# Diagonal scores packed side by side, one attention norm moved beside a down projection, output projections moved behind the values, the first pooling split anew

### What does this kernel compute?

```python
D_MODEL, BATCH, SEQ, N_HEADS, HEAD_DIM, V_DIM, D_FF = 1024, 16, 2048, 8, 64, 128, 2816
POOL_WINDOWS = (2, 4, 8, 16)

def multiscale_pool(h, w_pool, scale):
    # channel group g: mean over the last POOL_WINDOWS[g] positions minus the token,
    # then a (256, 256) linear map per group and a scale per channel
    ...

def conv_ffn(h, w_up, conv_w, conv_b, w_down):
    u = causal_dwconv(h @ w_up, conv_w, conv_b)          # 3 taps
    a, g = jnp.split(u, 2, axis=-1)
    return (jax.nn.silu(g) * a) @ w_down

def diff_attention(h, wq, lam, subln_g, wo, k, v, lam_init):
    # per head two causal softmaxes (two queries, two keys), one value of width 128
    attn = p[:, 0] - lam_full * p[:, 1]
    o = rmsnorm(attn @ v, subln_g) * (1.0 - lam_init)
    return o @ wo

def reference(x, ...):
    x = x + multiscale_pool(rmsnorm(x, norm_g[0, 0]), pool_w[0], pool_scale[0])
    x = x + conv_ffn(rmsnorm(x, norm_g[0, 1]), w_up[0], conv_w[0], conv_b[0], w_down[0])
    k, v = split(rmsnorm(x, kv_norm) @ w_kv)
    x = x + diff_attention(rmsnorm(x, norm_g[1, 0]), wq[0], lam[0], subln_g[0], wo[0], k, v, lam_init)
    x = x + conv_ffn(rmsnorm(x, norm_g[1, 1]), w_up[1], conv_w[1], conv_b[1], w_down[1])
    return rmsnorm(x, final_norm)
```

### Which lines change?

Four things are changed.

- Diagonal units: the second key tile's scores leave out 128 queries that are wholly masked and are written right behind the first's, so that one unit is 896 or 384 columns wide instead of 1024 or 512. Exponential, masks and values follow this layout.
- Tile 1's attention norm is taken out of tile 0's stream of units. Its squares, sums and roots are made beside the down projection of the feed-forward part before, as tile 0's already are; its first 8 scaled chunks are written during tile 0's value projections and the other 8 in tile 0's attention. For that the two H buffers change parts in tile 1.
- In tiles 1 and 2 the output projection of the tile before comes behind the values: column block 0 ahead of the first two units of scores, blocks 1 to 7 behind them. The values use PSUM banks 0 to 3 there.
- First pooling: one of DVE's three window sums goes to POOL; the first normed tile is made by ACT (gain) and POOL (root) instead of DVE; the first feed-forward matmuls wait for each chunk of the two tiles instead of for the last.

A product of 4 columns on DVE is also written in another form. The diff, with little context and without the declarations:

```diff
@@ -84,9 +84,11 @@
         ITEMS += [(kind, _s, _t, n) for kind in "kq" for n in range(4)]
-        if _t:
+        if _t == 3:
             ITEMS += [("o", _s, _t - 1, n) for n in range(4)]
         ITEMS += [("v", _s, _t, n) for n in range(4)]
+        if _t in (1, 2):
+            ITEMS += [("o", _s, _t - 1, n) for n in range(4)]
     ITEMS += [("up", _s, 1, 0, i) for i in range(6)] + [("o", _s, 3, n) for n in range(4)]
@@ -95,7 +97,7 @@
 FIRST = {}
-FIRST_VECTOR = [(0, 7), (1, 7), (1, 6)]
+FIRST_VECTOR = [(0, 7), (1, 7)]
 for _n, (_t, _c) in enumerate((t, c) for t in range(2) for c in ORDER if (t, c) not in FIRST_VECTOR):
@@ -110,7 +112,7 @@
-    extra = {3 if t == 0 else 2: ("a", s, t + 1)} if t < 3 else {2: ("f", 1, s, 0), 4: ("f", 1, s, 1)}
+    extra = ({2: ("a", s, t + 1)} if t else {}) if t < 3 else {2: ("f", 1, s, 0), 4: ("f", 1, s, 1)}
     units = []
@@ -124,6 +126,16 @@
+def kv_half(t):
+
+    return int(t == 1)
+
+
+def late(t):
+
+    return t in (1, 2)
+
+
 def pools(s, l, sti):
@@ -138,7 +150,7 @@
     if l == 0:
-        return [("a", s, 0)]
+        return [("a", s, 0), ("a", s, 1)]
     return [("f", 1, s, 2), ("f", 1, s, 3)] if sti == 0 else []
@@ -310,7 +323,7 @@
         def by_pool(nk):
-            return nk[0] == "a" and nk[2] > 0 or nk[:2] == ("f", 1) and nk[3] < 2
+            return nk[0] == "a" and nk[2] > 1 or nk[:2] == ("f", 1) and nk[3] < 2
@@ -409,7 +422,7 @@
                             p = up_pair(u, q)
-                            if q == 0:
+                            if q == 0 and u:
                                 pe.wait_ge(hnorm.sem, hnorm.at(("f", l, s, 2 * sti + 1), 7))
@@ -419,6 +432,9 @@
                             for kc in range(8):
+                                if u + q == 0:
+                                    pe.wait_ge(hfirst_n.sem, hfirst_n.at(kc))
+                                    pe.wait_ge(hnorm.sem, hnorm.at(("f", 0, 0, 1), kc))
                                 for half in range(2):
@@ -542,14 +558,14 @@
                         for kc in range(8):
-                            i = pe.matmul(bank(m % 4), lhsT=w[:, kc, 128 * (j % 2):128 * (j % 2) + 128], rhs=H[m // 8][:, kc, :],
+                            i = pe.matmul(bank(m % 4), lhsT=w[:, kc, 128 * (j % 2):128 * (j % 2) + 128], rhs=H[(kv_half(t) + m // 8) % 2][:, kc, :],
                                           start=kc == 0, stop=kc == 7)
                         i.then_inc(proj_mm.sem, proj_mm.one(T, m))
                         if m >= 3:
                             largest(m - 3)
                         if t and m in (2, 4, 7, 10):
                             turned((s, t - 1), m // 3)
-                    if t:
+                    if t == 3:
                         for j in range(8):
@@ -562,18 +578,18 @@
                                 pe.wait_ge(vcp_a.sem, vcp_a.at(T, n - 4))
-                        elif t and n < 2:
+                        elif t == 3 and n < 2:
                             pe.wait_ge(kqmax.sem, kqmax.at(T, 14 + n))
-                        elif t:
+                        elif t == 3:
                             pe.wait_ge(xatt.sem, xatt.at((s, t - 1), 4 + n))
-                        b = n % 4 if t == 0 else 4 + n % 4
-                        if t == 0 and n < 4:
+                        b = n % 4 if t < 3 else 4 + n % 4
+                        if t < 3 and n < 4:
                             pe.wait_ge(proj_sq.sem, proj_sq.at(T, 12 + n))
                         for kc in range(8):
-                            i = pe.matmul(bank(b, 0, 256), lhsT=H[0][:, kc, 128 * (n % 4):128 * (n % 4) + 128], rhs=w[:, kc, :],
+                            i = pe.matmul(bank(b, 0, 256), lhsT=H[kv_half(t)][:, kc, 128 * (n % 4):128 * (n % 4) + 128], rhs=w[:, kc, :],
                                           start=kc == 0, stop=kc == 7)
                         i.then_inc(vmm.sem, vmm.one(T, n))
-                        if t == 0 and n < 3:
+                        if t < 3 and n < 3:
                             largest(13 + n)
@@ -588,7 +604,7 @@
                                 pe.wait_ge(lnorm.sem, lnorm.at(units[U - 2][1]))
-                        elif t == 0:
+                        elif t < 3:
                             pe.wait_ge(vcp_a.sem, vcp_a.at(T, 12 + 2 * U))
@@ -602,11 +618,15 @@
                             kt = 2 * kp + e
-                            m = pe.matmul(bank(b + e, lo), lhsT=KT[:, head, 128 * kt:128 * kt + 128], rhs=QZ[c][:, head, lo:512],
+                            if e == 0 or i < 0:
+                                out, first = bank(b + e, lo), lo
+                            else:
+                                out, first = bank(b + 1, 0, 384 - lo), lo + 128
+                            m = pe.matmul(out, lhsT=KT[:, head, 128 * kt:128 * kt + 128], rhs=QZ[c][:, head, first:512],
                                           start=True, stop=i < 0 or mask_after(t))
                         if i >= 0 and not mask_after(t):
-                            for e in range(2):
-                                m = pe.matmul(bank(b + e, lo + 128 * e, lo + 128 * e + 128), lhsT=ident, rhs=negmask, start=False, stop=True)
+                            for out in (bank(b, lo, lo + 128), bank(b + 1, 0, 128)):
+                                m = pe.matmul(out, lhsT=ident, rhs=negmask, start=False, stop=True)
                         m.then_inc(s_mm.sem, s_mm.one(T, p, kp))
@@ -624,16 +644,25 @@
                                 pe.wait_ge(vcp_v.sem, vcp_v.at(T, 15))
+                                if p and late(t):
+                                    pe.wait_ge(xatt.sem, xatt.at((s, t - 1), 7))
                         for e in range(2):
                             kt = 2 * kp + e
+                            early = 128 * (kt - 4 * t) if e and i >= 0 else 0
                             for q in range(max(0, kt - 4 * t), 4):
+                                at = 512 * e + 128 * q - early
                                 m = pe.matmul(bank(bo + q // 2, 129 * (q % 2), 129 * (q % 2) + 129),
-                                              lhsT=PT[v % 3][:, 512 * e + 128 * q:512 * e + 128 * q + 128], rhs=Vb[:, kt, head, 0:129],
+                                              lhsT=PT[v % 3][:, at:at + 128], rhs=Vb[:, kt, head, 0:129],
                                               start=kt == 0 and q % 2 == 0, stop=kt == 4 * t + q, skip_group_check=True)
                         m.then_inc(pv_mm.sem, pv_mm.one(T, p, kp))
+                    if late(t):
+                        out_proj((s, t - 1), 0)
                     scores(0)
                     scores(1)
+                    if late(t):
+                        for j in range(1, 8):
+                            out_proj((s, t - 1), j)
                     v = 0
@@ -712,6 +741,8 @@
                                 act.wait_ge(hpool.sem, hpool.at(p[1], p[2], 7))
+                            elif p == ("f", 0, 0, 0):
+                                act.wait_ge(hfirst_n.sem, hfirst_n.at(7))
                             elif p[0] == "z":
@@ -726,7 +757,8 @@
                     act.wait_ge(lnorm.sem, lnorm.at(nk))
-                    act.activation(out=bank(b), in_=bank(b), func=AF.Exp, scale=-0.5).then_inc(rs.sem, rs.one(nk))
+                    act.activation(out=rbuf(nk)[:] if nk == ("f", 0, 0, 0) else bank(b), in_=bank(b), func=AF.Exp, scale=-0.5).then_inc(
+                        rs.sem, rs.one(nk))
@@ -846,7 +878,7 @@
                         act.copy(out=Vb[:, 4 * t + n % 4, n // 4 * 2:n // 4 * 2 + 2, 0:128],
-                                 in_=bank(n % 4 if t == 0 else 4 + n % 4, 0, 256).rearrange("p (h d) -> p h d", h=2)).then_inc(
+                                 in_=bank(n % 4 if t < 3 else 4 + n % 4, 0, 256).rearrange("p (h d) -> p h d", h=2)).then_inc(
                             vcp_a.sem, vcp_a.one(T, n))
@@ -870,9 +902,8 @@
                             act.wait_ge(pv_mm.sem, pv_mm.at(T, made[v - 3][0], made[v - 3][1]))
-                        src = PS[:, 1024 * (U % 2):1024 * (U % 2) + 1024].rearrange("p (e q) -> p e q", e=2)[:, :, lo:512]
-                        dst = PT[v % 3].rearrange("p (e q) -> p e q", e=2)[:, :, lo:512]
-                        act.activation(out=dst, in_=src, func=AF.Exp, bias=kq2[:, 16 + p // 2:17 + p // 2], scale=SM_SCALE).then_inc(
+                        hi = 896 - lo if i >= 0 else 1024
+                        act.activation(out=PT[v % 3][:, lo:hi], in_=PS[:, 1024 * (U % 2) + lo:1024 * (U % 2) + hi], func=AF.Exp, bias=kq2[:, 16 + p // 2:17 + p // 2], scale=SM_SCALE).then_inc(
                             expo.sem, expo.one(T, p, kp))
@@ -904,6 +935,12 @@
                     first_root(("f", 0, 0, t), 4 + t)
+                    if t == 0:
+                        for c in range(8):
+                            if c >= 4:
+                                act.wait_ge(hfirst_n.sem, hfirst_n.at(c - 4))
```

(47 more changed lines are left out.)

### Where does the old version spend its time?

How to read it: one execution, slowest core, us unless ns; L and a number is a source line. 1 busy time by engine, 2 the same in 40 slices (tenths; PEclk the granted TensorE clock), 3 DMA queues, 4 the chain that set the end, 5 groups by cost and what they waited for, 6 DMA issues and landing times.

```text
span 3286.4 us, 51672 instructions; the slowest of 8 cores (3279.3 to 3286.4 us)
## 1 busy us (share of the span) xinstructions
PE 3041.7 (93%) x17728; PEld 1539.9 (47%) x17728; DVE 1981.6 (60%) x2773; ACT 1669.1 (51%) x2141; POOL 1111.3 (34%) x1113
## 2 busy tenths in 40 slices
PE   3999999898989899999999999997898989999997
PEld 0444444555555554444444444444555555444443
DVE  6686783566343356559857858637463524672971
ACT  2462341438585864446346324325658588452642
POOL 4363241312222324236526624312213232340631
PEclk9999999989999999999999999998999999999998
DMA  6343453461506024456447434452350510553634
GB/s 146 58 82 57 69 95 60 78 101 18 90 7 98 2 49 83 82 99 138 74 77 158 74 69 77 85 93 50 65 92 13 85 20 14 84 88 60 126 62 96
DMA packets 72747, 244.17 MB, mean 74 GB/s; under 512 B 8080, under 2 KB 8720, under 8 KB 72496
## 3 DMA queue, kind: packets, MB, share of 16 engines
q0 software_dynamic: 53776, 206.95, 38.1%
q1 hardware_dynamic: 17568, 31.81, 3.3%
q10 hardware_dynamic: 1152, 2.10, 0.2%
HBM read 430.85 MB, written 16.78 MB: 136 GB/s over the span
## 4 chain that ended last, share of the span: by engine, by line
PE 65%; ACT 15%; DVE 9%; issue 6%; POOL 2%; DMA 1%; ACTq 0%; SPq 0%; DVEq 0%; POOLq 0%
PE PS L423 30%; PE PS L468 17%; ACT arena L875 14%; DVE arena L933 6%; PE PS L545 6%; PE PS L398 3%; PE PS L573 3%; PE PS L605 2%; PE PS L343 1%; DVE H L933 1%; PE PS L530 1%; DVE xTs L933 1%; POOL arena L1373 1%; ACT arena L767 1%; PE PS L630 0%
## 5 line engine op out<-in xcount | busy, mean ns | idle before, releaser
L423 PE MATMUL PS<-H,ring 128*128 128x512 bf16 x5632 | 1228.8, 380 | 29.1 <-DVE arena L933 21.9
L933 DVE SCALAR_TENSOR_TENSOR arena<-PS,vecs,arena 128x1023 f32<-128x1023 f32 x704 | 891.0, 1278 | 205.8 <-ACT uh L770 126.9
L423 PEld LDWEIGHTS PS<-H,ring 128*128 128x128 bf16 x5632 | 549.9, 98 | 699.3 <-issue 45.6
L767 ACT ACTIVATE arena<-PS,vecs 128x1024 f32<-128x1024 f32 x352 | 423.7, 1204 | 530.4 <-PE PS L423 529.2
L875 ACT ACTIVATE arena<-PS,kq 128x1024 bf16<-128x1024 f32 (+1 forms) x640 | 613.2, 1027 | 57.8 <-PE PS L605 31.6
L468 PE MATMUL PS<-arena 128*128 128x512 bf16 x2816 | 623.4, 380 | 7.6 <-DMA arena<-wdn 3.4
L1425 POOL TENSOR_TENSOR arena<-arena 128x1024 bf16<-128x1024 f32 x176 | 416.3, 2365 | 590.0 <-ACT arena L753 589.5
L468 PEld LDWEIGHTS PS<-arena 128*128 128x128 bf16 x2816 | 275.6, 98 | 342.4 <-issue 13.1
L605 PE MATMUL PS<-arena 128*128 128x512 bf16 (+1 forms) x1280 | 355.6, 360 | 75.2 <-ACT arena L875 73.1
L630 PE MATMUL PS<-arena 128*128 128x129 bf16 x4352 | 354.3, 221 | 30.3 <-POOL arena L1483 17.4
L630 PEld LDWEIGHTS PS<-arena 128*128 128x128 bf16 x4352 | 290.6, 98 | 151.3 <-issue 61.9
(11 more groups left out here) (111 smaller groups left out, 2352.8 us busy)
## 6 DMA issues: line engine op xcount, KB each, us to landing
ring<-wup POOLq DMA_DIRECT2D x176, 512.0 KB, 5.5
arena<-wdn POOLq DMA_DIRECT2D x64, 704.0 KB, 7.2
xTs<-xT SPq DMA_DIRECT2D x64, 256.0 KB, 8.6
ring<-wk POOLq DMA_DIRECT2D x32, 512.0 KB, 6.2
ring<-wq POOLq DMA_DIRECT2D x32, 512.0 KB, 7.7
ring<-wv POOLq DMA_DIRECT2D x32, 512.0 KB, 5.7
ring<-wo POOLq DMA_DIRECT2D x32, 512.0 KB, 5.5
outT<-xTs SPq DMA_DIRECT2D x56, 256.0 KB, 4.5
```

Of the source, the lines that this page charges most:

```text
L423: m = pe.matmul(bank(2 * p + half), lhsT=w[:, kc, 128 * part:128 * part + 128], rhs=H[half][:, kc, :], start=kc == 0, stop=kc == 7)
L767: act.activation(out=y, in_=PS[:, 1024 * p:1024 * p + 1024], func=AF.Identity, bias=vcol(C_CB + l * 44 + ch), scale=vcol(C_CW + (l * 3 + 2 ...
L933: return dve.scalar_tensor_tensor(out=out, in0=in0, scalar=scalar, in1=in1, op0=op0, op1=op1)
```

### How long did it take before?

| what | before |
| --- | --- |
| time, median of 3 runs | 3290.56 us (3286.41 to 3291.81) |
| the profiled execution's own time | 3287.94 us |
| its span on the slowest core (core 6) | 3286.4 us |
| spans of the eight cores | 3279.3 to 3286.4 us |
| PE busy | 3041.7 us (93%) |
| DVE, ACT, POOL busy | 1981.6 (60%), 1669.1 (51%), 1111.3 us (34%) |
| chain that ended last, by engine | PE 65%, ACT 15%, DVE 9% |
| attention of tile 0 of the first sequence, 624.70 to 681.50 us | PE busy 40.05, DVE 45.69, ACT 30.21, POOL 18.84 us of 56.80; granted clock 0.85 |
| attention of tile 1, most of it, 738.10 to 806.00 us | PE busy 56.09, DVE 39.54, ACT 59.97, POOL 16.82 us of 67.90; granted clock 1.00 |

### Faster or slower?

New time over old: 0.990, so faster.

The changed kernel takes 3253.22 us (median of 10 executions) against 3290.56 us: the ratio is 0.990, with a 95% interval of 0.988 to 0.992, so the change makes the kernel faster by 37 us.

The account below looks back on a forecast made before the run. PE, busy for 93% of the span, was taken as the bound, so only its waits in attention and at the start could be won: 12 + 21 - 5 + 4 + 8 = 40 us, so 3250 us, range 3234 to 3272.

Parts of the forecast that it names:

- Only the wide diagonal exponential counts: Attention of tiles 1 to 3: only the wide diagonal exponential is on the chain; 96 passes at 0.107 to 0.15 us, 12 us.
- Tile 0's attention: Tile 0: 8 scaled chunks moved out 6.7 us, norm's stop 3, narrower diagonal and 4-column product about 1; 21 us in all.
- What is paid for it: The norm's eight sums and some waiting for value copies, as DVE also scales there, take back 5 us.
- The moved output projections: Tiles 1 and 2: first two exponentials run beside the output projection, about 2 us in each of four tiles, half lost; 4 us.
- The start: Before the first feed-forward matmul: a window sum and 8 chunks off DVE, PE beginning with chunk 0; wins 8 us.
- POOL's longer list of work: At the start: POOL's chain grows; in the 3298 us counter-case it delays the start by 5 us; slower 0.04.

### Why was the prediction right?

The forecast was 3250 us, 40 us less; the kernel takes 3253.22 us, 37 us less (34.8 between the two profiled spans). The gain has no single source, and its parts nearly add up. The main one is the narrower diagonal exponentials: with the packing alone the kernel took 3275.2 us, 14.3 less than before. The norm moved out of tile 0 comes next: with it put back the kernel took 3263.0 us, 9.8 more. With the output projections put back it took 3256.8 us, 3.6 more, and the start ended 7.5 us earlier. That is 35 of the 37 us. (The median spans of the eight cores give 15 us for the packing and 10 for the norm, in the same order.) Tile 0 itself shows the largest change, from 94.7 and 95.1 us to 85.3 in the two sequences, 19 of the 35 us between the spans, since DVE's work and a norm in the middle of the scores had held PE up there; but other stages pay back a good part of it.

The prediction added up 12 us for the packing, 21 less 5 for tile 0, 4 for the projections and 8 for the start. Its mechanisms hold, but two sizes were off: the net gain of tile 0's term was too large and the packing's a little too small. That the sum came within 3 us of the measured time is in part luck.

- **Only the wide diagonal exponential counts (12 us forecast).** Right. With the packing alone, tiles 1 to 3 became 13.3 us shorter, 0.14 us in each of 96 passes, where the two exponentials of a pass together lost 0.21. The attention of tiles 2 and 3 won 0.11 and 0.12 us a pass, one exponential's 0.105. The chain of the kernel before had shown it: it went from the wide exponential through PE's next scores, with the narrow one beside them. In tile 1 the gain is 0.17 us a pass: from the diagonal scores on, PE is the chain there with the change, so its shorter scores count too.
- **Tile 0's attention (21 us forecast, 20.4 measured).** Right in the tile. (The prediction gave its attention as 56.8 us; that window ran 7.6 us into tile 1's projections, and the attention took 49.3 us. The 21 us were not worked out from it.) The attention is 20.4 us shorter in the two sequences, the tile as a whole, with its longer values, 19.1. Part by part, from the kernel before to the changed one, the tile shrinks by 0.1 and 0.7 us with the packing, by 0.6 and 0.5 more with the new form of the 4-column product (0.16 instead of 0.23 us when POOL is idle) and the parts that lie outside this tile, by 2.8 and 3.2 more when the norm's squares and sums leave the stream, and by 5.9 and 5.3 more when 8 of its 16 scaled chunks leave the attention. The first two steps are no larger than the scatter between the cores of one run, up to 0.9 us; the medians over the eight cores of the last two are 2.9 and 2.6, 5.7 and 5.5 us. The last step is the largest, and it shows what bounds the tile: 6.5 us of DVE work put back made the attention 6.6 us longer, though PE was busy for only 29 of its 46 us.
- **What is paid for it (5 us forecast).** The norm's eight sums cost 1.7 us in each down projection, and the value projections of tile 0, where DVE now scales 8 chunks, are 0.7 us longer: 4.8 us in the two sequences. The prediction's term ended there, and that is where it was too small. With the norm put back into the stream, tile 1 was also 2.6 us shorter in the two sequences and the up projection beside which the next sequence is pooled 1.6 us shorter, so that only 10 us came back; of the 16 us left after this deduction, some 14 were the norm's (6.7 and 3 us a sequence, less 5).
- **The moved output projections (4 us forecast).** The direction was right, the size too large: with them alone put back, the four tiles were 2.6 us longer. The prediction took two exponentials beside the projection as 2 us a tile and half of it as lost again. What is won is PE's wait for the first exponential, 0.93 us, and little more: 1.1 and 1.3 us in the attention of tiles 1 and 2. What is lost is less than half: 0.4 us a tile, as a largest-value sum, now between the value blocks, waits there for DVE.
- **The start (8 us forecast, 7.5 measured).** Right. The root of the second normed tile ends 3.4 us earlier (82.84 instead of 86.23 us), and the start by chunks gives the rest: with one wait for all chunks put back, the first up projection ended 3.7 us later (3.6 by the medians over the eight cores). POOL's longer list of work, which I feared, takes some back: ACT could begin the second tile's last squares 6.6 us earlier (at 76.41 instead of 82.98 us), but it had stood behind POOL until then and had all eight squares to do, 4.25 us instead of 1.29, so that only 3.4 of the 6.6 us reached the root.
- **What the sum left out.** Two costs of the moved chunks in stages that the prediction did not name. Tile 1 gained 3.4 and 2.9 us with the packing alone and only 2.4 in both sequences with the whole change: its first projections took 36.2 us, and 35.1 and 35.4 with the 8 scaled chunks put back into tile 0's attention. And the up projection beside which the next sequence is pooled took 175.6 us, 174.0 with those chunks put back. (Before the change it took 172.7 us on the profiled core, but 173.9 to 174.0 on six of the other seven, so the cost is 1.6 us rather than 2.9.) That both go with the chunks is shown. How is only argued: in the first, PE waits for DVE's last work on tile 0, which the earlier projections now meet sooner; in the second, DVE's 154 instructions took 159.94 us with the change and 158.58 with the chunks put back, perhaps because they met POOL's work at other moments.

### What carries over to other kernels?

In a loop with two buffers, see which operation of a pass lies on the chain before counting the cut of every one: here 27 us of ACT's work were cut in diagonal units and 14 us of time were won. Look at each tile by itself: ACT held the long tiles, but in the shortest one DVE's fixed work for each head did, and there moving work to a stage in which DVE had room won the tile 8.6 us a sequence. Then measure the move over the whole kernel: with the norm put back tile 0 gave back 17 us in the two sequences and the kernel only 10, since other stages had paid for the rest. When work is moved out of a phase, look at what it had covered: a reduction that ran unseen beside the output projection showed as a wait of 0.4 us a tile once it had gone.

### What was not expected of the hardware?

In tile 0's attention some scaled chunks (L970) take twice as long, always where POOL squares a head. In the changed kernel, DVE in order of time (two instructions merged in a row), then POOL:

```profile
641.02 2.19 DVE L970 SCALAR_TENSOR_TENSOR H<-xTs,vec,rstd 128x512 bf16<-128x512 f32 x2
...
644.02 1.41 DVE L970 SCALAR_TENSOR_TENSOR H<-xTs,vec,rstd 128x512 bf16<-128x512 f32 x2
```

```profile
641.31 1.35 POOL L1548 TENSOR_TENSOR arena<-arena 128x512 bf16<-128x512 bf16 x1 [5.21 <-DVE arena L970]
```

The pair beside POOL takes 2.19 us, of which the chunk that began at 641.68 us, while POOL's product was running, took 1.53; the next pair, with POOL idle, takes 1.41. So DVE's operation with two inputs from memory seems to stand until POOL's has ended. In each sequence it came 4 times among the 16 chunks of the kernel before and 2 times among the 16 of the changed one, each time 0.8 us: the 8 chunks that moved to the value projections (the eighth ends just behind them), beside which POOL only issues transfers, took 0.74 us each. That is part of why the move won. DVE's small operations meet the same: with the norm put back, a 4-column product beside POOL's squares took 1.03 us, and 0.16 when POOL was idle.

The Trainium skill, page "SBUF — State Buffer", section "SBUF: two separate sides", says that VectorE and GpSimd share one port pair as an exclusive lock, that a VectorE operation with two SBUF inputs needs it against a GpSimd operation that reads SBUF, and that whichever comes second waits for the whole instruction of the first. The trace agrees: 1.53 us against 0.74.
